# Skipping the zero rows ahead of the first token: a gather of x beside the weights, a later transpose, and another order of blocks on eight cores

## The chip, the cores and the metric

The kernel runs on all 8 cores of one Trainium2 chip, the same program on each, with its own copy of the inputs. Its time is the device time of the slowest core in microseconds.

## What is computed

One decoder layer over 512 tokens of width 1024, in float32: retention and a Conformer-like convolution beside each other, a gated merge, a feed-forward step of selected experts, and a last RMSNorm.

```
h = rms_norm(x, rms_mix_g)
q, k, v, g_ret, u_val, u_gate, gate_a, gate_b = split(h @ w_in)
a = retention_branch(q, k, v, g_ret)       # causal, rotary q and k, decay per head
b = conv_branch(u_val, u_gate)             # causal, 31 taps over the tokens
x = x + (sigmoid(gate_a) * a + sigmoid(gate_b) * b) @ w_out
hn = rms_norm(x, rms_ffn_g)
x = x + peer_ffn(hn, w_query, sub_keys, u_tab, v_tab)   # 8 heads x 16 experts per token
return rms_norm(x, rms_final_g)
```

Each token reads 128 experts of a table with 16384 rows; a row holds the expert's u and v, 8 KB together.

## The kernel before

**Blocks and windows.** The tokens are cut into 8 blocks of 64 (T), one for a core. Retention needs K and V of all earlier tokens, so a core computes over a window of 512 tokens that ends with its own block: `xw`, four tiles of 128 tokens (WT = 4). Where the window reaches ahead of the first token, the host has put rows of zeros. For block b the window has 448 - 64b zero rows; block 0 has 448 of them, block 7 none. Core c computes block c.

**Loads.** SyncE's queue (`sync`, L351 to L383) loads in a fixed order: the last tile of x (half of it by ScalarE's queue), small parameters, the weights of Q (load 0), the two of UV (loads 1 and 2), the rotary table, then the tiles 0 to 2 of x (L358, 512 KB each), constants, and from load 3 on the other weights, 1 MB each, in the order of `LOADS`. Loads 3 and 4 are UG, load 5 is K. Ten slots hold weights; a load that reuses a slot waits until TensorE has done with what was there (`LOAD_AFTER`).

**TensorE.** Its program is a fixed list (`JOBS` numbers it and gives out the PSUM banks). At the head: dummy matmuls, the transposes of the last tile of x, Q, UV (values of the convolution, for the last 96 tokens), the transposes XT of tiles 0 to 2 (`window`), CS (the rotary table spread over partitions), UG (gates of the convolution), K over all 512 tokens, then GR, GA, the scores SC, the products G, the output projections, and the queries QT. `window` transposes a tile in two parts of four; VectorE copies each part to `xT` and multiplies by `g_mix` on the way. K waits for all eight parts (`xT_done`, L492).

**Others.** ScalarE takes the sums of squares of each tile (`squares`), copies CS out, and applies the sigmoid to UG. VectorE does the taps of the convolution and picks the experts. GpSimd rotates K and then issues the gathers of expert rows (L862): 64 tiles of 128 rows, 1 MB each, in 8 buffers, the last two in halves (L872). The first gather needs the first expert indices (`take_experts`, L1160), which come at the end of the chain of projections. For each tile VectorE takes dot products with the u half (L1195), ScalarE a GELU, and TensorE adds up the v half with the weights (L653).

Of the kernel before, what the change touches and what calls it, by code (L numbers as in the profile page):

```python
# [18 lines left out]
P = 128  # L19
CORES = 8  # L20
SEQ = 512
# [19 lines left out]
SNT = SUBS * NT  # L41
TILES = STAGES * SNT
GAP = P
RMS_EPS, LN_EPS = 1e-6, 1e-5
NEG = -3.0e38

# [50 lines left out]


JOBS = [("XT", 2 * WT - 2), ("XT", 2 * WT - 1), ("Q", 0), ("RB", 0), ("UV", 0), ("UV", 1)]
JOBS += [("XT", i) for i in range(2 * WT - 2)] + [("CS", 0), ("CS", 1)] + [("UG", 0), ("UG", 1), ("K", 0), ("K", 1), ("GR", 0), ("GR", 1)]  # L100
JOBS += [("GA", i) for i in range(4)] + [("SC", 0), ("SC", 1)] + [("G", i) for i in range(4)] + [("CM", 0), ("RO", 0)]
JOBS += [("GB", 0), ("CV", 0), ("GB", 1), ("GB", 2), ("YT", 0), ("GB", 3)]
JOBS += [("PA", 0), ("PA", 1), ("PB", 0), ("PB", 1), ("MT", 0), ("MT", 1), ("WO", 0), ("WO", 1)]
# [61 lines left out]
    _used[_b[0]] += 1  # L165


def build(nc, xw, weights, table, keys, consts, params, rowp, rope, out):
    KB = 1024
    base = (nc.sbuf_base + 31) // 32 * 32  # L170

# [80 lines left out]
    spread = more("spread", [P, STAGES, 2, SUBS, 2 * TOKS, RANKS])  # L252
    idx = more("idx", [P, STAGES, SNT], U32)
    last_idx = more("last_idx", [P, 2, 2], U32)
    dots = more("dots", [P, TILES])
    ge = more("ge", [P, TILES])
    wide_w = more("wide_w", [P, Z_SLOTS, 2, (TOKS // 2 + 1) * NT - 1])
# [43 lines left out]
    def sem(name):  # L301
        return ctx.enter_context(nc.semaphore(name))
# [3 lines left out]
    ident_done, cst_in, prm_in, rope_in, rowp_in, key_in = (sem(n) for n in ("ident_done", "cst_in", "prm_in", "rope_in", "rowp_in", "key_in"))  # L306
    x_in = [sem(f"x_in{i}") for i in range(WT)]
    x_right_in, q_left_in = sem("x_right_in"), sem("q_left_in")
    w_in = [sem(f"w_in{i}") for i in range(len(SLOT_KB))]
    row_in = [sem(f"row_in{i}") for i in range(G_SLOTS)]  # L310
    last_v_in = [sem(f"last_v_in{i}") for i in range(2)]
# [38 lines left out]
    @block.sync  # L350
    def _(sp):  # L351
        def load(i):
            if LOAD_AFTER[i] is not None:
                done(sp, LOAD_AFTER[i])
            sp.dma_start(wslot[LOAD_SLOT[i]][:, :], weights[i][:, 0:2 * D]).then_inc(w_in[LOAD_SLOT[i]], 16)

        def load_x(tt):
            sp.dma_start(xr[:, tt, :], xw[tt * P:(tt + 1) * P, :]).then_inc(x_in[tt], 16)  # L358

        sp.dma_start(xr[:, WT - 1, 0:HD], xw[SEQ - P:SEQ, 0:HD]).then_inc(x_in[WT - 1], 16)  # L360
        sp.dma_start(prm[:, :], params).then_inc(prm_in, 16)
        sp.dma_start(wslot[0][:, 0:D], weights[0][:, 0:D]).then_inc(q_left_in, 16)
        sp.dma_start(wslot[0][:, D:], weights[0][:, D:2 * D]).then_inc(w_in[0], 16)
        load(1)
        load(2)
        sp.dma_start(thin_rope[:, :], rope).then_inc(rope_in, 16)
        for tt in range(WT - 1):
            load_x(tt)
        sp.dma_start(cst[:, P:], consts).then_inc(cst_in, 16)
        for i in range(3, 6):  # L370
# [12 lines left out]
        sp.wait_ge(out_done, 16)  # L383

    @block.tensor
    def _(pe):
# [92 lines left out]
        pe.wait_ge(diag_done, 1)  # L479
        end(pe.matmul(b[:, 0:P], ones[:, :], rdiag[:, :], start=True, stop=True))  # L480
        columns("UV", 2, xT[:, :, SEQ - CW:], CW)
        for tt in range(WT - 1):
            window(tt)
        pe.wait_ge(rope_in, 16)
        for w in range(2):
            b = start(("CS", w))
            end(pe.matmul(b, thin_rope[:, 2 * SEQ:], thin_rope[:, w * SEQ:(w + 1) * SEQ], start=True, stop=True))
        columns("UG", 2, xT[:, :, SEQ - CW:], CW)

        load = FIRST_LOAD["K"]  # L490
        weights_in(load)
# [208 lines left out]
    def _(act):  # L700
# [12 lines left out]
            act.activation(junk[:, :], xr[:, tt, :], ACT.Square, accum_out=ssq[:, tt:tt + 1]).then_inc(sq_done, 1)  # L713

        act.dma_start(xr[:, WT - 1, HD:], xw[SEQ - P:SEQ, HD:]).then_inc(x_right_in, 16)
        act.wait_ge(x_right_in, 16)
        squares(WT - 1)
        act.wait_ge(r2_done, 1)
        act.activation(rst3, r2[:, WT - 1:WT], ACT.Sqrt).then_inc(rt3_done, 1)
        for half in range(2):  # L720
            act.activation(x1[half * T:(half + 1) * T, :], xr[T:, WT - 1, half * HD:(half + 1) * HD], ACT.Copy).then_inc(own_done, 1)
        for tt in range(WT - 1):
            act.wait_ge(sq_done, tt + 1)
            squares(tt)
        for w in range(2):
            copy_out(("CS", w), cs[:, w, :]).then_inc(cs_done, 1)
            free(("CS", w), cs_done, w + 1)
        act.wait_ge(ug_done, 1)
        act.activation(wide(sg[:, :, :]), wide(sg[:, :, :]), ACT.Sigmoid).then_inc(sg_done, 1)
        for j in range(2):  # L730
            copy_out(("K", j), kraw[:, j, :]).then_inc(kraw_done, 1)
            free(("K", j), kraw_done, j + 1)
# [90 lines left out]
    @block.gpsimd  # L823
    def _(pool):
        steps = [0]

        def step(ins):
            ins.then_inc(pool_step, 1)
            steps[0] += 1
            return steps[0]  # L830

        pool.memset(ident, 1.0).then_inc(ident_done, 1)
        pool.wait_ge(ident_done, 1)
        pool.affine_select(ident, ident, [[-1, P]], ALU.is_equal, 0.0, base=0, channel_multiplier=1).then_inc(ident_done, 1)
        pool.memset(wide_w[:, :, :, :], 0.0).then_inc(zero_done, 1)
        pool.memset(mean512[:, :], 1.0 / (CH * P)).then_inc(pair_done, 1)
        pool.wait_ge(ident_done, 2)
        for half in range(2):
            pool.tensor_tensor(pair[:, half, :], ident[:, 0:T], ident[:, T:], ALU.add).then_inc(pair_done, 1)

        pool.wait_ge(cs_done, 2)
        for j in range(2):
            pool.wait_ge(kraw_done, j + 1)
            for w in range(2):
                n = step(pool.tensor_tensor(ktmp[:, 2 * j + w, :], kraw[:, j, :], cs[:, w, :], ALU.mult))  # L845
        pool.wait_ge(pool_step, n)
        pool.tensor_tensor(krot[:, 0, :], ktmp[:, 0, :], ktmp[:, 3, :], ALU.subtract).then_inc(krot_done, 1)
        pool.tensor_tensor(krot[:, 1, :], ktmp[:, 1, :], ktmp[:, 2, :], ALU.add).then_inc(krot_done, 1)

        pool.wait_ge(cst_in, 16)  # L850
        done(pool, last_read(LATE_SLOTS))
        pool.wait_ge(pair_done, 3)
        for q in range(2 * TOKS):
            tq = q % TOKS
            pool.tensor_copy(sel[:, :, q * RANKS:(q + 1) * RANKS], bc(pair[:, 0, tq * NT:(tq + 1) * NT], 2, RANKS)).then_inc(sel_done, 1)  # L855

        for g in range(TILES - 2):
            if g % NT == 0:
                pool.wait_ge(idx_done, g // NT + 1)
            if g >= G_SLOTS:  # L860
                done(pool, ("V", g - G_SLOTS))
            pool.indirect_dma_start(rows[:, g % G_SLOTS, :, :].rearrange("p a d -> p (a d)"), None, table,  # L862
                                    bass.IndirectOffsetOnAxis(idx[:, g // SNT, g % SNT:g % SNT + 1], 0)).then_inc(row_in[g % G_SLOTS], 16)

        pool.wait_ge(idx_done, SUBS * STAGES + 1)
        for part in range(2):
            for i in range(2):
                g = TILES - 2 + i
                if part == 0:
                    done(pool, ("V", g - G_SLOTS))  # L870
                arrived = row_in[g % G_SLOTS] if part == 0 else last_v_in[i]
                pool.indirect_dma_start(rows[:, g % G_SLOTS, part, :], None, table.rearrange("n (a d) -> (n a) d", a=2),  # L872
                                        bass.IndirectOffsetOnAxis(last_idx[:, i, part:part + 1], 0)).then_inc(arrived, 16)

    @block.vector
    def _(dve):
# [15 lines left out]
        dve.memset(hs[:, 0, :], 0.0).then_inc(warm_in, 1)  # L892
        dve.memset(ones[:, :], 1.0).then_inc(ones_in, 1)
        dve.memset(eps, RMS_EPS).then_inc(eps_done, 1)
        copied = [0]

        def window(tt):
# [36 lines left out]
            free((job, 0), signal, 1)  # L934

        conv_in("UV", val, val_done)
        for tt in range(WT - 1):
            window(tt)
        conv_in("UG", sg, ug_done)
        dve.wait_ge(sq_done, WT)  # L940
        inverse_square(slice(0, WT - 1))

# [322 lines left out]
    return np.concatenate([parts[name] for name, _ in CONSTS[1:]], axis=1).astype(np.float32)  # L1265


def rotary_tables(core):


    import numpy as np
    inv = (1.0 / (np.float32(10000.0) ** (np.arange(HALF, dtype=np.float32) / np.float32(HALF)))).astype(np.float32)
    pos = np.arange(SEQ, dtype=np.float32) + np.float32(T * (core + 1) - SEQ)
    ang = (pos[:, None] * inv[None, :]).astype(np.float32).astype(np.float64)
    copies = np.tile(np.eye(HALF), (1, H))
    return np.ascontiguousarray(np.concatenate([np.cos(ang).T, np.sin(ang).T, copies], axis=1).astype(np.float32))
# [67 lines left out]
```

## Time and profile before

| | |
|---|---|
| median of 3 runs | 350.03 us (337.86 to 352.41) |
| the profiled execution | 336.85 us |
| its span on the slowest core, core 0 | 335.0 us |
| spans of the other cores | 333.1 to 334.9 us |
| busy on core 0: TensorE, VectorE, GpSimd, ScalarE | 263.5, 182.9, 75.3, 56.2 us |
| moved by DMA on core 0 | 106.89 MB, 319 GB/s |
| of these gathers (queue q0), other loads (q1) | 67.11 MB, 39.10 MB |

The time of an execution is a little more than its longest span. Busy times overlap, and a matmul's end is modelled. Three runs of one kernel lie up to 4% apart, while the cores of one execution end within 2 us.

### The profile page before, as it was taken

To read this page: it belongs to the slowest core of one execution; us is meant where nothing else is said; L and a number is where in the kernel's file an instruction comes from. 1 tells how busy PE (TensorE), PEld (TensorE's weight loads), DVE (VectorE), ACT (ScalarE), POOL (GpSimd) and SP (SyncE) were. 2 spreads that over 40 slices of the span, in tenths; PEclk is the share of its full clock that TensorE was granted. 3 is DMA by queue.
4 is the path that set the end of the run, shared out by engine and by line. 5 is a ranking of instruction groups with operands and counts; after the bars stand their busy time and mean duration, and the time that the engine had idled before them with its cause. 6 is when DMAs were issued, how large, how long until landed. Compare 5 with 4: busy or idle time off the path is not lost.

```text
span 335.0 us, 4603 instructions; the slowest of 8 cores (333.1 to 335.0 us)
## 1 busy us (share of the span) xinstructions
PE 263.5 (79%) x1604; PEld 126.2 (38%) x1604; DVE 182.9 (55%) x694; ACT 56.2 (17%) x113; POOL 75.3 (22%) x98
## 2 busy tenths in 40 slices
PE   8999999999999974858695697496976476676682
PEld 7898443885355542213232232121421121121120
DVE  2231999953222583796536874688533434434453
ACT  4142122123500242220004000030000000000003
POOL 2000053000210071241222244222234223322400
PEclk9999999999999998795879789967598987776878
DMA  7999999999999999999999999999999999999981
GB/s 175 314 330 331 328 335 328 322 335 324 343 332 332 335 341 329 334 315 340 317 335 339 338 336 329 329 330 348 319 316 337 338 331 321 346 335 330 338 282 44
DMA packets 16066, 106.89 MB, mean 319 GB/s; under 512 B 1798, under 2 KB 2310, under 8 KB 3756
## 3 DMA queue, kind: packets, MB, share of 16 engines
q0 software_dynamic: 9504, 67.11, 59.9%
q1 hardware_dynamic: 6252, 39.10, 35.7%
q10 hardware_dynamic: 288, 0.39, 0.4%
q8 instruction: 13, 0.21, 0.2%
q14 instruction: 9, 0.07, 0.1%
HBM read 106.33 MB, written 0.26 MB: 318 GB/s over the span
## 4 chain that ended last, share of the span: by engine, by line
DMA 44%; PE 37%; DVE 10%; issue 3%; SPq 2%; POOL 2%; ACT 1%; POOLq 0%; DVEq 0%; ACTq 0%
DMA rows<-table,idx 34%; PE psum L427 10%; PE psum L653 6%; DMA wslot<-weights 5%; DVE rows L1195 5%; DMA rows<-table,last_idx 5%; PE psum L523 4%; PE psum L497 4%; PE psum L442 3%; PE psum L644 3%; PE psum L415 2%; DVE picked L1140 2%; POOL rows L862 1%; PE psum L548 1%; PE psum L512 1%
## 5 line engine op out<-in xcount | busy, mean ns | idle before, releaser
L1195 DVE SCALAR_TENSOR_TENSOR rows<-rows,psum 128x1024 f32<-128x1024 f32 x64 | 78.1, 1221 | 68.7 <-DMA rows<-table,idx 63.8
L644 PE MATMUL psum<-hsplit,sel 64*128 64x512 f32 x256 | 53.3, 507 | 55.7 <-DVEq L890 55.4
L862 POOL DMA_INDIRECT rows<-table,idx x62 | 58.7, 946 | 152.3 <-PE psum L653 121.0
L653 PE MATMUL psum<-rows,wide_w 128*32 128x512 f32 x512 | 82.6, 773 | 1.7 <-DMA rows<-table,last_idx 1.7
L644 PEld LDWEIGHTS psum<-hsplit,sel 64*128 64x128 f32 x256 | 23.3, 219 | 98.5 <-DVEq L890 89.0
L804 ACT ACTIVATE ge<-dots 128x2 f32<-128x2 f32 (+1 forms) x34 | 6.9, 203 | 161.6 <-DVE rows L1195 161.5
L653 PEld LDWEIGHTS psum<-rows,wide_w 128*32 128x32 f32 x512 | 15.5, 129 | 45.1 <-issue 35.0
L960 DVE SCALAR_TENSOR_TENSOR cacc<-cpad,prm,cacc 128x64 f32<-128x64 f32 x120 | 30.2, 328 | 0.1
L415 PE MATMUL psum<-xT,wslot 128*128 128x96 f32 (+1 forms) x160 | 18.5, 276 | 1.0 <-DMA wslot<-weights 1.0
L415 PEld LDWEIGHTS psum<-xT,wslot 128*128 128x128 f32 x160 | 18.1, 192 | 2.1 <-issue 1.4
L427 PE MATMUL psum<-wslot,hT 128*64 128x512 f32 (+1 forms) x96 | 18.0, 524 | 0.0
L427 PE MATMUL psum<-wslot,hnT 128*64 128x256 f32 x128 | 15.5, 393 | 0.1
L1208 DVE TENSOR_TENSOR wide_w<-ge,gm 128x16 f32<-128x16 f32 (+1 forms) x34 | 6.4, 187 | 16.5 <-ACT ge L804 16.1
L845 POOL TENSOR_TENSOR ktmp<-kraw,cs 128x512 f32<-128x512 f32 x4 | 5.3, 1353 | 42.9 <-ACT kraw L703 42.9
L523 PE MATMUL psum<-scm,xr 128*128 128x256 f32 x64 | 14.0, 379 | 0.0
L497 PE MATMUL psum<-xT,wslot 128*128 128x512 f32 x32 | 13.9, 593 | 0.0
L523 PEld LDWEIGHTS psum<-scm,xr 128*128 128x128 f32 x64 | 12.2, 190 | 1.7
L427 PEld LDWEIGHTS psum<-wslot,hnT 128*64 128x64 f32 x128 | 8.9, 142 | 7.5 <-issue 3.2
L855 POOL CAST sel<-pair 128x64 fp32r<-128x64 f32 x16 | 2.9, 238 | 36.5 <-issue 36.5
L1140 DVE SCALAR_TENSOR_TENSOR picked<-cst,pf,cande 128x54 bf16<-128x54 f32 (+1 forms) x56 | 10.7, 255 | 0.0
L427 PEld LDWEIGHTS psum<-wslot,hT 128*64 128x64 f32 x96 | 6.7, 137 | 9.2 <-issue 8.1
L497 PEld LDWEIGHTS psum<-xT,wslot 128*128 128x128 f32 x32 | 6.0, 190 | 7.2 <-issue 7.2
(186 smaller groups left out, 224.9 us busy)
## 6 DMA issues: line engine op xcount, KB each, us to landing
wslot<-weights SPq DMA_DIRECT2D x33, 1024.0 KB, 23.7
xr<-xw SPq DMA_DIRECT2D x3, 512.0 KB, 15.4
wslot<-weights SPq DMA_DIRECT2D x2, 512.0 KB, 8.2
keyT<-keys SPq DMA_DIRECT2D x1, 1024.0 KB, 15.4
rows<-table,idx POOLq DMA_INDIRECT x62, 18.4
xr<-xw ACTq DMA_DIRECT2D x1, 256.0 KB, 3.5
xr<-xw SPq DMA_DIRECT2D x1, 256.0 KB, 3.4
cst<-consts SPq DMA_DIRECT2D x1, 173.0 KB, 15.5
```

The source lines that it names most:

```text
L415: mm = pe.matmul(b[:, t * n:(t + 1) * n], w[:, c, :], rhs[:, c, :], start=(c == 0), stop=(c == DC - 1))
L427: mm = pe.matmul(b[half * T:(half + 1) * T, 0:n], lhs(c), w[:, q, half * n:(half + 1) * n], start=(c == 0), stop=(c == chunks - 1))
L442: mm = pe.matmul(b[half * T:(half + 1) * T, 0:2 * P], lhs(c), w[:, half * HD + piece * 2 * P:half * HD + (piece + 1) * 2 * P], start=(fres ...
L497: mm = pe.matmul(b, w[:, c, :], xT[:, c, :], start=(c == 0), stop=(c == DC - 1))
L523: mm = pe.matmul(b[:, j * H * T:(j + 1) * H * T], xr[:, mt, c * P:(c + 1) * P], scm[:, mt, :], start=(mt == 0), stop=(mt == WT - 1))
L644: mm = pe.matmul(psum[:, BANK["BC", g][half], :], sel[tok, g % NT, :], hsplit[tok, part, :], start=(part == 0), stop=(part == 1))
L653: mm = pe.matmul(psum[q * 32:(q + 1) * 32, ACC, :], wide_w[:, g % Z_SLOTS, th, NT - 1 - n:NT - 1 - n + T // 2], rows[:, slot, 1, half * HD ...
L804: act.activation(ge[:, batch.start:batch.stop], dots[:, batch.start:batch.stop], ACT.Gelu).then_inc(gelu_done, 1)
L862: pool.indirect_dma_start(rows[:, g % G_SLOTS, :, :].rearrange("p a d -> p (a d)"), None, table, bass.IndirectOffsetOnAxis(idx[:, g // SNT ...
L960: ins = dve.scalar_tensor_tensor(cacc[:, ch, :], src, PR("dww", ch * TAPS + k), cacc[:, ch, :], ALU.mult, ALU.add)
L1140: n_k = step(dve.scalar_tensor_tensor(picked[:, k, 0:n], C("iota")[:, 0:n], pf[:, s, k:k + 1], cande[:, s, 0:n], ALU.is_equal, ALU.mult, a ...
L1195: dve.scalar_tensor_tensor(u, u, 1.0, psum[:, b:b + 2, :].rearrange("p b d -> p (b d)"), ALU.mult, ALU.mult, accum_out=dots[:, g:g + 1]).t ...
```

## The change

Five things change together:

- Tiles 0 to 2 of `xr` are no longer loaded by SyncE's queue. VectorE sets them to zero at the start, and GpSimd gathers their rows from `xw` by a list of row numbers, one indirect DMA for each tile. A zero row's number is 512, out of bounds, and is left out by the bounds check. The list (`xrow`, 128x3) is loaded by ScalarE's queue.
- GpSimd issues these gathers when load 1, the first of UV, has landed.
- TensorE does CS and UG right after UV, and the transposes XT of tiles 0 to 2 after UG, just ahead of K. VectorE takes UG out ahead of copying the XT parts.
- ScalarE copies CS out ahead of the squares, and applies the sigmoid between the squares of tiles 1 and 2.
- Core c computes block `BLOCK[c]`; the host puts the results back in order. Rows gathered are then 0, 384, 0, 320, 64, 256, 128 and 192 on cores 0 to 7.

```diff
+BLOCK = [0, 7, 1, 6, 2, 5, 3, 4]
...
-JOBS += [("XT", i) for i in range(2 * WT - 2)] + [("CS", 0), ("CS", 1)] + [("UG", 0), ("UG", 1), ("K", 0), ("K", 1), ("GR", 0), ("GR", 1)]
+JOBS += [("CS", 0), ("CS", 1), ("UG", 0), ("UG", 1)] + [("XT", i) for i in range(2 * WT - 2)] + [("K", 0), ("K", 1), ("GR", 0), ("GR", 1)]
...
@@ sync
-        for tt in range(WT - 1):
-            load_x(tt)
         sp.dma_start(cst[:, P:], consts).then_inc(cst_in, 16)
...
@@ tensor
         columns("UV", 2, xT[:, :, SEQ - CW:], CW)
-        for tt in range(WT - 1):
-            window(tt)
         pe.wait_ge(rope_in, 16)
         for w in range(2):
             b = start(("CS", w))
             end(pe.matmul(b, thin_rope[:, 2 * SEQ:], thin_rope[:, w * SEQ:(w + 1) * SEQ], start=True, stop=True))
         columns("UG", 2, xT[:, :, SEQ - CW:], CW)
+        for tt in range(WT - 1):
+            window(tt)
...
@@ scalar
         act.dma_start(xr[:, WT - 1, HD:], xw[SEQ - P:SEQ, HD:]).then_inc(x_right_in, 16)
+        act.dma_start(x_row[:, :], xrow).then_inc(x_row_in, 16)
...
+        for w in range(2):
+            copy_out(("CS", w), cs[:, w, :]).then_inc(cs_done, 1)
+            free(("CS", w), cs_done, w + 1)
         for tt in range(WT - 1):
             act.wait_ge(sq_done, tt + 1)
             squares(tt)
-        for w in range(2):
-            copy_out(("CS", w), cs[:, w, :]).then_inc(cs_done, 1)
-            free(("CS", w), cs_done, w + 1)
-        act.wait_ge(ug_done, 1)
-        act.activation(wide(sg[:, :, :]), wide(sg[:, :, :]), ACT.Sigmoid).then_inc(sg_done, 1)
+            if tt == WT - 3:
+                act.wait_ge(ug_done, 1)
+                act.activation(wide(sg[:, :, :]), wide(sg[:, :, :]), ACT.Sigmoid).then_inc(sg_done, 1)
...
@@ gpsimd
+        pool.wait_ge(x_row_in, 16)
+        pool.wait_ge(w_in[1], 16)
+        for tt in range(WT - 1):
+            pool.wait_ge(x_zero_done, tt + 1)
+            pool.indirect_dma_start(xr[:, tt, :], None, xw, bass.IndirectOffsetOnAxis(x_row[:, tt:tt + 1], 0),
+                                    bounds_check=SEQ - 1, oob_is_err=False).then_inc(x_in[tt], 16)
...
@@ vector
+        for tt in range(WT - 1):
+            dve.memset(xr[:, tt, :], 0.0).then_inc(x_zero_done, 1)
...
         conv_in("UV", val, val_done)
+        conv_in("UG", sg, ug_done)
         for tt in range(WT - 1):
             window(tt)
-        conv_in("UG", sg, ug_done)
...
@@ host
+def window_rows(block):
+    row = np.arange(SEQ - P)
+    return np.where(row >= SEQ - T * (block + 1), row, SEQ).reshape(WT - 1, P).T.astype(np.uint32)
```

## Rows read from the trace of the kernel before

**Rows 1.** The page's second section, core 0: GB/s in 40 equal slices

```profile
GB/s 175 314 330 331 328 335 328 322 335 324 343 332 332 335 341 329 334 315 340 317 335 339 338 336 329 329 330 348 319 316 337 338 331 321 346 335 330 338 282 44
```

**Rows 2.** Spans of the cores

```profile
core 0: 335.0 us, clock 0.884
...
core 4: 333.8 us, clock 0.884
```

**Rows 3.** Chain that ended last, core 0: start us, duration us, what

```profile
8.31 17.87 DMA wslot<-weights
...
26.32 7.36 PE psum L415 x64
33.67 13.76 PE psum L497 x32
...
116.61 1.13 POOL rows L862
...
313.85 15.23 DMA rows<-table,last_idx
```

**Rows 4.** Timeline, core 0, 0 to 48 us: start, busy us, engine, line

```profile
0.93 0.27 DVE L892 MEMSET hs<- 128x256 f32 x1 [0.93 <-PEq L1337]
...
5.38 1.53 DVE L902 TENSOR_TENSOR xT<-psum,prm 128x512 f32<-128x512 f32 x2 [4.03 <-PE psum L461]
...
13.93 7.38 PE L415 MATMUL psum<-xT,wslot 128*128 128x96 f32 x64 [0.50 <-DMA wslot<-weights]
...
21.15 2.78 PE L461 MATMUL psum<-cst,xr 128*128 128x128 f32 x24
...
22.05 4.88 DVE L902 TENSOR_TENSOR xT<-psum,prm 128x512 f32<-128x512 f32 x6
...
23.86 1.98 PE L487 MATMUL psum<-thin_rope 32*128 32x512 f32 x4
...
33.71 0.56 DVE L933 TENSOR_TENSOR sg<-psum,rrow 128x384 f32<-128x384 f32 x1 [6.78 <-PE psum L415]
```

**Rows 5.** The page's DMA issues: engine, count, KB each, us to landing

```profile
xr<-xw SPq DMA_DIRECT2D x3, 512.0 KB, 15.4
...
cst<-consts SPq DMA_DIRECT2D x1, 173.0 KB, 15.5
thin_rope<-rope SPq DMA_DIRECT2D x1, 144.0 KB, 13.7
```

**Rows 6.** Timeline of SyncE's queue, core 0

```profile
5.24 2.55 SPq L358 DMA_DIRECT2D xr<-xw  x3
...
91.70 0.33 SPq L378 DMA_DIRECT2D keyT<-keys  x1
```

**Rows 7.** DMA queues, core 0, in 120 to 122, 122 to 124, 124 to 126 us

```profile
q1 hardware_dynamic: 77, 0.58, 78.1%
q0 software_dynamic: 17, 0.14, 21.3%
...
q0 software_dynamic: 51, 0.42, 62.9%
q1 hardware_dynamic: 37, 0.24, 34.9%
...
q1 hardware_dynamic: 16, 0.10, 15.0%
```

**Rows 8.** Windows, 121 to 124 us, core 2 and then core 3

```profile
121.00:124.00 3.00, 1.97 (x18) 1.09 (x14) 2.96 (x20) 1.37 (x3) 2.29 (x3) 1.00 0.99 374
...
121.00:124.00 3.00, 2.09 (x11) 1.24 (x12) 2.76 (x23) 1.53 (x4) 2.45 (x3) 0.74 0.79 218
```

**Rows 9.** Window of core 0 until 91.7 us; last column GB/s

```profile
0.00:91.70 91.70, 88.92 (x519) 61.64 (x520) 50.21 (x178) 26.48 (x42) 11.62 (x26) 1.00 0.98 315
```

**Rows 10.** Timeline of GpSimd, core 4: its first gather of expert rows

```profile
121.54 1.13 POOL L862 DMA_INDIRECT rows<-table,idx  x1 [23.64 <-DVE idx L1160]
```

More of the change, by code:

```diff
@@ L165, with build @@
     _used[_b[0]] += 1
-def build(nc, xw, weights, table, keys, consts, params, rowp, rope, out):
+def build(nc, xw, weights, table, keys, consts, params, rowp, rope, xrow, out):
     KB = 1024
@@ L254, in build @@
     last_idx = more("last_idx", [P, 2, 2], U32)
+    x_row = more("x_row", [P, WT - 1], U32)
     dots = more("dots", [P, TILES])
@@ L308, in build @@
     x_right_in, q_left_in = sem("x_right_in"), sem("q_left_in")
+    x_row_in, x_zero_done = sem("x_row_in"), sem("x_zero_done")
     w_in = [sem(f"w_in{i}") for i in range(len(SLOT_KB))]
@@ L355, in load @@
             sp.dma_start(wslot[LOAD_SLOT[i]][:, :], weights[i][:, 0:2 * D]).then_inc(w_in[LOAD_SLOT[i]], 16)
-        def load_x(tt):
-            sp.dma_start(xr[:, tt, :], xw[tt * P:(tt + 1) * P, :]).then_inc(x_in[tt], 16)
         sp.dma_start(xr[:, WT - 1, 0:HD], xw[SEQ - P:SEQ, 0:HD]).then_inc(x_in[WT - 1], 16)
@@ L1265, in constants, with rotary_tables @@
     return np.concatenate([parts[name] for name, _ in CONSTS[1:]], axis=1).astype(np.float32)
-def rotary_tables(core):
+def window_rows(block):
+    import numpy as np
+    row = np.arange(SEQ - P)
+    return np.where(row >= SEQ - T * (block + 1), row, SEQ).reshape(WT - 1, P).T.astype(np.uint32)
+def rotary_tables(block):
     import numpy as np
     inv = (1.0 / (np.float32(10000.0) ** (np.arange(HALF, dtype=np.float32) / np.float32(HALF)))).astype(np.float32)
-    pos = np.arange(SEQ, dtype=np.float32) + np.float32(T * (core + 1) - SEQ)
+    pos = np.arange(SEQ, dtype=np.float32) + np.float32(T * (block + 1) - SEQ)
     ang = (pos[:, None] * inv[None, :]).astype(np.float32).astype(np.float64)
@@ L1333 @@
     maps = []
-    for core in range(CORES):
-        maps.append({"xw": np.ascontiguousarray(padded[core * T:core * T + SEQ]),
-                     "rope": rotary_tables(core), **shared})
+    for block in BLOCK:
+        maps.append({"xw": np.ascontiguousarray(padded[block * T:block * T + SEQ]), "xrow": np.ascontiguousarray(window_rows(block)),
+                     "rope": rotary_tables(block), **shared})
     nc = bacc.Bacc("TRN2", target_bir_lowering=False, num_devices=1)
-    order = ("xw", "weights", "table", "keys", "consts", "params", "rowp", "rope")
-    args = [nc.dram_tensor(name, maps[0][name].shape, F32, kind="ExternalInput").ap() for name in order]
+    order = ("xw", "weights", "table", "keys", "consts", "params", "rowp", "rope", "xrow")
+    args = [nc.dram_tensor(name, maps[0][name].shape, U32 if name == "xrow" else F32, kind="ExternalInput").ap() for name in order]
     out = nc.dram_tensor("out", (P, HD), F32, kind="ExternalOutput").ap()
@@ L1342 @@
     r = run(nc, maps, core_ids=list(range(CORES)))
-    return np.concatenate([r.results[core]["out"].reshape(2, T, HD).transpose(1, 0, 2) for core in range(CORES)], axis=0).reshape(1, SEQ, D)
+    return np.concatenate([r.results[core]["out"].reshape(2, T, HD).transpose(1, 0, 2) for core in map(BLOCK.index, range(CORES))], axis=0).reshape(1, SEQ, D)
```

## The prediction

> **What bounds the kernel now.** I read the page's second section first: bytes per slice are flat at about 330 GB/s from the third slice to the last but two [rows 1]. The core's DMA engines are the resource that never rests, first with weights, then with gathered expert rows. The profiled execution has a span of 335.0 us on core 0 and the cores end within 2 us of each other; core 4 has 333.8 [rows 2].
>
> A saturated stream doesn't by itself say what an edit is worth, so the chain of waits comes next [rows 3]. It has three parts. Until 26.18 us it is DMA: the first weight load of the gate projection UG lands, issued at 8.31. From 26.32 to 116.61 it is nearly all TensorE: UG, 7.36 us; K, 13.76 us from 33.67; then every projection up to the first expert indices, without one long wait for a weight. From 116.61, when GpSimd issues the first gather, it is DMA again until 329.08. So two things have to be ready near 120 us: the end of the weight stream and the first gather. Whether time can be gained or lost at the front depends on which is later.
>
> The queue view shows how they meet [rows 7]. Between 120 and 122 us the weight queue still moves 0.58 MB and the gather queue 0.14 MB; between 122 and 124 it is 0.24 against 0.42; between 124 and 126 the weight queue has 0.10 MB left. At 330 GB/s the 0.14 MB are 0.4 us, and with a part of the engines still on weights they begin at about 121.0: 4.4 us after the issue at 116.61. Weights left at 121.0 are half of 0.58, 0.24, 0.10 and a small rest, together 0.65 to 0.75 MB, or 2.1 us of the stream. That is all the cover there is. If gathers start later by d, the stream loses d less 2.1 us, and the end moves by about that, since from then on 67 MB of gathers have to pass at the same rate.
>
> **What the change does to the bytes.** The three loads of 512 KB [rows 5] are 1.57 MB on each core, 4.8 us at 330 GB/s. Gathered instead are rows from 448-64b on, for block b: none for blocks 0 and 1, then 64, 128, 192, 256, 320, and all 384 for block 7. Block 7 sits on core 1 and saves nothing; its neighbour core 0 has block 0 and saves 1.57 MB. The time is that of the slowest core, so what matters is core 1, and whether core 0's saving reaches it.
>
> That neighbours share something is seen in one place [rows 8]: from 121 to 124 us core 3 moves 218 GB/s, because it has no gather yet, and core 2 moves 374, where both usually have 330. So a core beside an idle one gains some 40 GB/s. The pair in use moves 660; 1.57 MB are 2.4 us at that rate if they become free for both. Trainium skill, "DMA: Bandwidth & Descriptors", Specifications, puts the limit at 716 GB/s for the two cores of one HBM stack, near 358 each; by that figure the saving would be 2.2 us, and rows 8 agree that the pair has a common limit.
>
> **What it does to the order.** Added at the head are three memsets on VectorE. One of 128x256 took 0.27 us [rows 4]; at four times the size 1.1, bounds 0.5 (half as long, as fixed cost allows) and 1.1; three are at most 3.3 us after 1.35, so done by 4.7, before the first window copy at 5.38 (same rows), which covers them. Without this cover each would cost its length. The index load is one more issue on ScalarE's queue, ahead of squares that wait for x there: nothing. SP loses three issues, 2.55 us [rows 6]; the following weights are issued earlier, but land by the stream, so nothing. GpSimd waits for the first UV load and then issues three gathers of about 1.1 us [rows 3]; behind them stands only the rotation of K, which comes after 33.67 + 6: nothing.
>
> The moved step is what costs. Before, 24 transposes (2.78 us) and their six copies on VectorE (4.88 us, from 22.05) ran between UV and UG, while UG's weights were on their way until 26.18. After, TensorE does UV, then CS (1.98 us), then UG, then transposes, and K waits for all six copies [rows 4]. Let T be the end of UG. VectorE first takes UG out (0.56 us), then copies six times (4.88 us): K begins at T + 5.6. Before it began at T with T = 33.68. Hence K is later by T + 5.6 - 33.7.
>
> On core 0 (no gather bytes) UV ends at 21.3 and CS at 23.4. Between the second UV load and the first UG load stand rope, constants and the load itself, 144, 173 and 1024 KB [rows 5], 1.37 MB or 4.2 us; before, 2.95 MB or 8.9 us, so the second UV load lands at 17.3 and UG's now at 21.5. UG is then bound by TensorE: T = 23.5 + 7.36 = 30.9, K at 36.5, d = 2.8.
>
> On core 1 the gather is issued when the first UV load is in, at 13.9 [rows 4], and with the 4.4 us above its bytes flow from 18.3. The second UV load is in by then. At equal shares the remaining 1.04 MB to UG's first load end at 24.6; the second lands when the total is as before, at 29.4, and TensorE has 3.7 us left behind it: T = 33.1, K at 38.7, d = 5.0. If the gather gets a smaller share, the weights come as on core 0, x lands by 33 at a third of the stream (1.57 MB at 0.11 MB/us from 18.3), and d = 2.8 to 3.3. I take 3.5 for core 1, nearer to the low end, and keep 2.8 and 5.6 (T no earlier than before) as bounds. Trainium skill, same page, Queues, rings and completion order, has each engine go round the queues packet by packet; as x rows are 4 KB and weight rows 8 KB, that is the one-third share, so d = 2.8 to 3.3, and equal shares would give 5.0. No row settles it: between 122 and 124 the gather had 62.9% against 34.9% [rows 7], but there the weight queue was running out.
>
> Nothing behind K takes the delay up: no long DMA wait is in the chain, VectorE's convolution begins after the same copies, and the rotation on GpSimd follows K. So the first gather comes at 116.6 + d.
>
> **Does the weight stream keep up?** Loads wait for slots that TensorE frees, so they are issued later by d too. The thinnest point is at 91.7, when keys are issued [rows 6]: 28 loads, x and the small ones are 31.9 MB, and 315 GB/s for 91.7 us are 28.9 [rows 9]. The backlog of 3.0 MB is 9.1 us, less 3.5 on core 1: covered. On core 0 it is 9.1 - 2.8 - 4.8 = 1.5 us: covered barely, and a gap of 1 to 2 us there is hidden by the larger one before the gathers.
>
> **Sum.** Core 1: d - 2.1 = 1.4 us later, less 0.4 that it gains while core 0 idles for 5 us (40 GB/s for 5 us are 0.2 MB, 0.6 us), so +1.0; bounds +0.3 and +3.5. Core 0: 2.8 us later but with no weights left beside gathers, +0.7. Core 4 bears on the size [rows 2, 10]: its first gather was issued at 121.54, 4.9 us behind core 0's, and yet it ended 1.2 us sooner. So the rule "later start, later end" holds only within about 2 us, and I go no higher. 336.85 us of the profiled execution (335.0 of span, 1.85 around it) become 338.0, a factor of 1.0034. That execution stands 3.8% under the median of 350.03; the runs shown reach from 337.86 to 352.41 with no change at all. On the median the factor gives 351.2.
>
> **Rivals.**
> 1. *The pair's saved bytes reach the slowest core and the delay is free*, as core 4 suggests: -2.4 us, 334.5 of the profiled one. Against: the gap before the gathers is exactly where those bytes were. A gain of over 2% needs 6.7 us, more than the 4.8 us of all x traffic; only several errors of mine at once give that.
> 2. *Full delay*: d = 5.6 on core 1 and loads that run dry as well: +3.5 to +6, 341.5. For: only 2.1 us of cover. Against: core 4.
> 3. *K waits for x.* If the gather's queue gets a small share beside the weights, x lands late on core 1, the transposes start late and every projection behind them. It costs over 2% when d is above 8.8, that is K after 42.5 and x after about 40: 1.57 MB in 22 us, under 22% of the stream. At 15% x lands at 50, d = 18, and the time is 350 against 336.85. Against: 62.9% in the only place where the two queues meet.
> 4. *Zero rows aren't skipped*: the gather reads as much as before on all cores; then all are like core 1, +1 to +3.5.
>
> **How the numbers follow.** Forecast 0.55, rival 1 0.20, rival 2 0.12, rival 3 0.06, rival 4 0.05, a gain above 2% 0.02. Two per cent is about what a measurement of this kernel can tell from none. Slower by over 2%: rival 3 and a little of rival 2, 0.08. Faster: 0.03. Within: 0.89. For the range the ratio goes from 0.993 (rival 1) to 1.013 (rival 2's lower half); on the median that is 347.6 to 354.6, the forecast's own range. As equal runs of this kernel differ by 4%, and a median of few can lie near the lowest one, the lower end is 335.5, the lowest run (337.86) with rival 1's gain.
>
> **What would show it.** In the profile after: UG's matmuls from about 23.5 on core 0 and 24 to 26 on core 1; K's at 36.5 and 37 to 39; the first gather issued at 119.4 and 120 to 122; a slice near 120 us with less than 300 GB/s on core 0; core 0's total smaller by 1.57 MB, core 1's the same; the last gather landed at 329.5 to 331. It is wrong if K starts no later than before, if x lands after 33 us on core 1, if the stream shows no gap on core 0, or if the end moves against the first gather by more than 2 us.

## The result, and the profile after

The changed kernel took 340.12 us (median of 6 runs, 338.74 to 340.71) against 337.17 us of the kernel before (median of 6 runs): a ratio of 1.009, 95% interval 1.0064 to 1.0117. It is slower by 3.0 us, where 1.2 us were forecast (338.0 against 336.85). The median of 350.03 that stood ahead of the prediction held two runs in which the cores of a die had a lower granted clock; ratios here leave such runs out (without those two before's median is 336.42 us, 3.7 us under the changed kernel's), and where a session (a set of runs made together on one chip) left none of a kernel, the cores with a granted clock above 0.87 are compared.

The profiled execution took 339.66 us. Its cores, to be read beside [rows 2]: core 1, with all 384 rows to gather, is now the slowest, and core 0, with none, ends 5.7 us sooner. Core 0 moved 105.32 MB in place of 106.89, and core 1 the same 106.89 as before, as forecast.

```profile
core 0: 332.2 us, clock 0.905
core 1: 337.9 us, clock 0.880
```

The second section of the page (core 1), beside [rows 1]. Slices are 8.4 us. Slice 13 (from 101 us) and slice 16 (from 127 us) fall to 252 and 223 GB/s; before, no slice but the first and the last two was below 314 on core 0.

```profile
GB/s 139 321 341 336 331 339 357 301 326 345 338 311 252 301 318 223 282 348 315 339 346 332 341 336 331 345 332 324 322 335 340 337 338 340 338 330 344 339 363 76
```

The head on core 1, TensorE in the timeline. In order: Q, UV, CS, UG, the 24 transposes, K. The fence after it has the same core before the change.

```profile
11.84 4.87 PE L413 MATMUL psum<-xT,wslot 128*128 128x64 f32 x32 [0.74 <-DMA wslot<-weights]
...
17.04 9.21 PE L413 MATMUL psum<-xT,wslot 128*128 128x96 f32 x64
...
26.18 1.98 PE L483 MATMUL psum<-thin_rope 32*128 32x512 f32 x4
...
28.09 7.38 PE L413 MATMUL psum<-xT,wslot 128*128 128x96 f32 x64
...
35.31 2.94 PE L459 MATMUL psum<-cst,xr 128*128 128x128 f32 x24
...
41.19 15.67 PE L495 MATMUL psum<-xT,wslot 128*128 128x512 f32 x32 [2.95 <-issue]
```

```profile
22.01 2.78 PE L461 MATMUL psum<-cst,xr 128*128 128x128 f32 x24
24.72 1.98 PE L487 MATMUL psum<-thin_rope 32*128 32x512 f32 x4
26.98 7.36 PE L415 MATMUL psum<-xT,wslot 128*128 128x96 f32 x64 [0.28 <-DMA wslot<-weights]
34.18 13.93 PE L497 MATMUL psum<-xT,wslot 128*128 128x512 f32 x32
```

K begins 5.72 us after the end of UG (28.09 + 7.38 = 35.47), as the copies on VectorE have to pass first; 2.95 us of that TensorE stands still. And K takes 15.67 us where it took 13.93. All eight cores of this execution show a K of 15.4 to 16.7 us. The windows tell why: the granted clock is 1.00 (2.4 GHz) until K starts and 0.51, nearly all of it at the lower level of 1.2 GHz, in K's first 3.5 us. The rows are core 0's, from the wait to K's start and from there; the column before the last two is the granted clock.

```profile
31.00:37.20 6.20, 3.16 (x29) 2.92 (x28) 4.71 (x7) 1.57 (x3) 0.00 (x0) 1.00 0.99 334
37.20:40.70 3.50, 3.44 (x4) 1.51 (x5) 3.17 (x14) 0.00 (x0) 0.00 (x0) 0.51 1.00 332
```

The stop does not always do this. In two further executions of the changed kernel (*after_again* and *after_c*, below) 13 of 16 cores had the longer K, and three took 13.97 us after a stop all the same, as core 2 of *after_c*:

```profile
36.80 13.97 PE L495 MATMUL psum<-xT,wslot 128*128 128x512 f32 x32 [3.10 <-issue]
```

Core 1 had a lower clock at its head too: 0.57 from 14 to 22 us, and so UV took 9.21 us and not 7.38. It had waited 0.74 us for Q's weights, but that wait alone does not decide it: core 7 waited 2.05 us for the same weights, had a clock of 1.00 from 12.3 to 23.6 us, and its UV took 7.41. What decides it stays open.

The first gather of expert rows on core 1, after and (second fence) before. It is 8.75 us later. In the same place core 0 went from 116.61 to 122.08.

```profile
126.02 1.00 POOL L869 DMA_INDIRECT rows<-table,idx  x1 [23.62 <-DVE idx L1169]
```

```profile
117.27 1.14 POOL L862 DMA_INDIRECT rows<-table,idx  x1 [23.63 <-DVE idx L1160]
```

What the pair of cores 0 and 1 moves meanwhile, windows 118 to 124 and 124 to 130 us, core 0's two rows first; the last columns are the DMA share and GB/s. Core 0 has run out of weights and has no gather: 127 GB/s, while core 1 rises to 367. Then it is the other way round. Before the change both had 320 to 340 in these stretches.

```profile
118.00:124.00 6.00, 5.09 (x40) 2.78 (x38) 4.47 (x33) 1.81 (x5) 1.62 (x2) 1.00 0.45 127
124.00:130.00 6.00, 4.90 (x36) 2.75 (x36) 5.68 (x38) 2.49 (x4) 4.48 (x5) 1.00 0.92 362
...
118.00:124.00 6.00, 5.33 (x50) 3.38 (x48) 3.51 (x23) 1.82 (x3) 0.00 (x0) 1.00 0.98 367
124.00:130.00 6.00, 5.09 (x32) 2.43 (x30) 4.51 (x32) 2.63 (x5) 3.17 (x4) 1.00 0.40 128
```

Last, the stretch from the first to the last byte of expert rows on core 1, after and then before. It is 203.0 us at 331 GB/s after, with gathers alone in it, and 207.9 us at 327 before, with the tail of the weights in it. So the stretch starts 7.8 us later and is 4.9 us shorter, and its end moves by 2.9 us.

```profile
128.60:331.60 203.00, 146.81 (x878) 48.56 (x878) 120.55 (x459) 22.20 (x56) 60.41 (x64) 0.83 0.99 331
```

```profile
120.80:328.70 207.90, 145.73 (x877) 47.22 (x876) 119.58 (x453) 22.06 (x55) 59.43 (x64) 0.84 0.98 327
```

### The profile page after: what moved, and what is told of

It reads as the page before. It is cut to its first block, busy times and chain, and to the rows that moved or that the text cites. A ratio compares the mean times of both kernels' runs of the same rounds, so it can differ in the third digit from the quotient of the medians.

```text
span 337.9 us, 4611 instructions; the slowest of 8 cores (332.2 to 337.9 us)
## 1 busy us (share of the span) xinstructions
PE 269.1 (80%) x1604; PEld 130.2 (39%) x1604; DVE 185.8 (55%) x697; ACT 56.2 (17%) x113; POOL 78.5 (23%) x101
## 2 busy tenths in 40 slices
DMA packets 16210, 106.89 MB, mean 316 GB/s; under 512 B 1942, under 2 KB 2454, under 8 KB 3900
## 4 chain that ended last, share of the span: by engine, by line
PE 46%; DMA 30%; DVE 15%; issue 4%; ACT 2%; POOL 1%; another core or an unknown queue 1%; POOLq 0%; SPq 0%; DVEq 0%; ACTq 0%
DMA rows<-table,idx 22%; PE psum L425 10%; PE psum L651 7%; PE psum L413 6%; DVE rows L1204 6%; DMA rows<-table,last_idx 5%; PE psum L495 5%; PE psum L521 4%; PE psum L642 3%; PE psum L440 3%; DVE picked L1149 3%; DMA wslot<-weights 3%; PE psum L546 1%; PE psum L510 1%; PE psum L459 1%
## 5 line engine op out<-in xcount | busy, mean ns | idle before, releaser
L642 PE MATMUL psum<-hsplit,sel 64*128 64x512 f32 x256 | 52.6, 502 | 49.1 <-DVEq L897 44.9
L651 PE MATMUL psum<-rows,wide_w 128*32 128x512 f32 x512 | 81.7, 765 | 1.5 <-DVE wide_w L1217 1.2
L642 PEld LDWEIGHTS psum<-hsplit,sel 64*128 64x128 f32 x256 | 22.6, 213 | 93.3 <-DVEq L897 73.4
L651 PEld LDWEIGHTS psum<-rows,wide_w 128*32 128x32 f32 x512 | 15.4, 127 | 43.9 <-issue 31.4
L413 PE MATMUL psum<-xT,wslot 128*128 128x96 f32 (+1 forms) x160 | 21.5, 302 | 0.7 <-DMA wslot<-weights 0.7
L413 PEld LDWEIGHTS psum<-xT,wslot 128*128 128x128 f32 x160 | 21.2, 218 | 1.9 <-issue 1.9
L495 PE MATMUL psum<-xT,wslot 128*128 128x512 f32 x32 | 15.7, 653 | 2.9 <-issue 2.9
L425 PE MATMUL psum<-wslot,hnT 128*64 128x256 f32 x128 | 16.2, 407 | 0.1
L495 PEld LDWEIGHTS psum<-xT,wslot 128*128 128x128 f32 x32 | 6.6, 208 | 11.5 <-issue 11.5
```

Source lines behind the costliest of these rows:

```text
L413: mm = pe.matmul(b[:, t * n:(t + 1) * n], w[:, c, :], rhs[:, c, :], start=(c == 0), stop=(c == DC - 1))
L425: mm = pe.matmul(b[half * T:(half + 1) * T, 0:n], lhs(c), w[:, q, half * n:(half + 1) * n], start=(c == 0), stop=(c == chunks - 1))
L495: mm = pe.matmul(b, w[:, c, :], xT[:, c, :], start=(c == 0), stop=(c == DC - 1))
L642: mm = pe.matmul(psum[:, BANK["BC", g][half], :], sel[tok, g % NT, :], hsplit[tok, part, :], start=(part == 0), stop=(part == 1))
L651: mm = pe.matmul(psum[q * 32:(q + 1) * 32, ACC, :], wide_w[:, g % Z_SLOTS, th, NT - 1 - n:NT - 1 - n + T // 2], rows[:, slot, 1, half * HD ...
```

## The experiments

**The order alone.** The kernel before, with direct loads of all of x ahead of UG's weights and blocks as they were, and only this (VectorE and ScalarE in the matching order):

```
 columns("UV", ...)
-window(0..2)
 CS
 columns("UG", ...)
+window(0..2)
 K
```

> The kernel before with nothing changed but the order: CS and UG ahead of the transposes of tiles 0 to 2, and ScalarE and VectorE in the matching order. x is loaded by SyncE's queue as before, all rows, and core c computes block c. Theory (the order costs): UG waits for its weights until 26.3 as before, K begins 5.6 us after UG's end, near 39.3, and runs its first part at the lower clock, 15.7 us in place of 13.9. The first gather of expert rows comes near 124 in place of 116.6 to 121.5, and the ratio to before is 1.007 to 1.012, as for the whole change. Rival (the gather of x costs, by its slow share or its index load at the head): 0.998 to 1.003 here, since nothing is gathered.

Measured: 1.0305 (1.0272 to 1.0339). It was run again in one session with the changed kernel itself (*after_c*), with the changed kernel without its new placement (*blocks_undone_b*) and with *direct_between_b*, a variant described further below, so that the four can be compared.

> The kernel before with the new order alone, all x loaded directly ahead of UG's weights. Theory: slower than after_c by 3 to 5 us on every core, since UG waits for its weights until 26, which stops TensorE and lowers its clock in UG as well as in K: first gathers 125 to 127 against before's 116 to 118; ratio 1.025 to 1.032. Rival (the gather is the cost): faster than after_c.

> The changed kernel as the measure for the three beside it. Theory: slowest core a heavy one, first gather at 124 to 126, its end 4 to 5 us behind the slowest core of before that kept its clock; ratio to before 1.009 to 1.016.

Measured: order alone 1.0226 (1.0197 to 1.0254), all of the change 1.0099 (1.0067 to 1.0131). The order costs more than the whole loss, and the gather (with the placement, which is told apart below) gives a good half of it back. Core 1 of the order alone shows the two stops:

```profile
27.92 10.42 PE L415 MATMUL psum<-xT,wslot 128*128 128x96 f32 x64 [3.72 <-DMA wslot<-weights]
38.17 2.78 PE L461 MATMUL psum<-cst,xr 128*128 128x128 f32 x24
44.06 15.67 PE L497 MATMUL psum<-xT,wslot 128*128 128x512 f32 x32 [3.10 <-issue]
```

UG waits 3.72 us for weights that stand behind x in the queue, then takes 10.42 us in place of 7.36, since the clock has fallen; and before K the same happens again. With x out of the queue, UG's weights are in when TensorE comes to them: that is what the gather is worth. My first expectation had the wait in UG but not the clock in it, so its range (1.007 to 1.012) ended too low; the second (1.025 to 1.032) was a little too high.

The two sessions differ by more than their intervals. In the first, first gathers at 125.1 to 127.1 us cost 10.2 us against the kernel before, whose cores had a median span of 329.6 us there; in the second, first gathers at 126.4 to 128.9 cost 7.8 us, and before's cores had 333.5. So a late first gather shows more in a session in which the kernel before is quicker. Why the sessions differ stays open.

**Placement.** `BLOCK = [0, 1, 2, 3, 4, 5, 6, 7]` in the changed kernel.

> The changed kernel with core c computing block c; so cores 6 and 7 gather 320 and 384 rows side by side, cores 0 and 1 none. Theory (order): the time is set by TensorE's chain and the ratio stays near that of the whole change, 1.007 to 1.013, with cores 6 and 7 slowest, as core 7 has no partner that leaves it bandwidth. Rival (the placement is what costs or saves): off by more than 0.005 from the whole change, to either side.

> The changed kernel with core c computing block c. Theory (the latest first gather sets the time, whoever the neighbour is): within 0.3% of after_c, first gather of core 7 at 124 to 126. Rival (a neighbour with fewer bytes helps the heavy core): 0.5% or more slower than after_c.

Measured: 1.0128 (1.0095 to 1.0162) in one session and 1.0117 (1.0094 to 1.0139) beside *after_c*'s 1.0099. The medians of the second session are 341.16 and 339.95 us. Two heavy cores side by side (6 and 7) cost at most some tenths of a per cent, and the intervals overlap: an effect of the placement is not shown.

**The old order with the gather.** Transposes ahead of UG again, gather and placement kept.

> The changed kernel with the old order: the gather of x and the order of blocks stay, the transposes of tiles 0 to 2 stand ahead of UG again. Theory (order): cores with few gathered rows are as before or 1 to 2 us ahead of it at the first gather (K near 33), but on core 1 x lands only at 37, so that UG and K behind it start late: K near 46, first gather near 131, and core 1 alone sets the time, 1.015 to 1.025. Rival (pair bandwidth decides, start times don't matter): 0.995 to 1.0.

Measured: 1.0434 (1.0413 to 1.0456), worse than either theory. Core 1 is the slowest. Its x landed at 35.9 us, as expected, but its transposes stood still for 4.60, 2.63 and 2.72 us, CS took 3.78 us in place of 1.98 and UG 9.99 in place of 7.38, so K began at 51.37 and not near 46. That core 1 waits for x was expected; that core 0, which gathers no row at all, waits as well was not. Core 0, transposes tile by tile, UG, K:

```profile
24.36 1.10 PE L459 MATMUL psum<-cst,xr 128*128 128x128 f32 x8 [2.83 <-DMA xr<-xw,x_row]
27.19 1.97 PE L459 MATMUL psum<-cst,xr 128*128 128x128 f32 x8 [1.73 <-DMA xr<-xw,x_row]
30.32 1.97 PE L459 MATMUL psum<-cst,xr 128*128 128x128 f32 x8 [1.17 <-DMA xr<-xw,x_row]
35.93 10.47 PE L413 MATMUL psum<-xT,wslot 128*128 128x96 f32 x64
46.23 13.93 PE L495 MATMUL psum<-xT,wslot 128*128 128x512 f32 x32
```

Its queues from 20 to 34 us (queue, packets, MB, share) explain it, and below them from 24 to 27 us. In the gather's queue q0 are 428 packets with 0.00 MB, and in the 3 us in which both queues had work they are as many as those of the weights, 140 and 140. So a row that the bounds check leaves out moves nothing but still takes its turn beside the weights' packets of 8 KB. The three gathers issued from 15.1 on are reported as landed at 24 to 30 us although they brought nothing.

```profile
q1 hardware_dynamic: 655, 4.79, 98.5%
q0 software_dynamic: 428, 0.00, 1.7%
...
q1 hardware_dynamic: 140, 1.02, 99.4%
q0 software_dynamic: 140, 0.00, 2.6%
```

(The changed kernel has the same picture on its core 0, with 432 packets in q0.) On core 1 of the changed kernel, where rows do move, the share that the prediction left open can be read, 24 to 34 us:

```profile
q1 hardware_dynamic: 304, 2.20, 68.8%
q0 software_dynamic: 306, 1.12, 31.4%
```

The packets are equal in number, 306 and 304, and the bytes are 1.12 against 2.20 MB: rows of 4 KB get 34%, a third. The Trainium skill, "DMA: Bandwidth & Descriptors", Queues, rings and completion order, says that an engine goes round its queues packet by packet; this trace agrees, with 306 against 304. So x lands at 35 to 37 us on the cores with the most rows (1, 3, 5 and 7), and TensorE waits for the last tile on cores 3, 5 and 7, as on core 3 here:

```profile
35.61 1.97 PE L459 MATMUL psum<-cst,xr 128*128 128x128 f32 x8 [2.51 <-DMA xr<-xw,x_row]
```

**The wait ahead of K, filled.** Dummy matmuls whose results nobody reads, between the transposes and K of the changed kernel: 13 of them, then 6.

```
 window(0..2)
+warm(6)
 K
```

> The changed kernel with 13 more dummy matmuls of 128x256 between the transposes of tiles 0 to 2 and K, some 2.9 us in the wait of 3.1 us; their results are never read. Theory (the wait also costs through the clock): the granted clock stays at its upper level at K, K takes 13.9 in place of 15.7 us, and the first gather comes 1.8 us sooner, 120.3 on core 0; ratio 1.004 to 1.008. Rival (the clock falls for another reason, or the time doesn't follow the first gather): K at 15.7 us, ratio 1.009 as for the whole change.

Measured with 13: 1.0202 (1.0172 to 1.0231), where at most 1.008 was expected. K took 13.9 us on all cores, but 13 of them last 5.78 us, more than the wait, so K started 2.3 us late (I had reckoned 0.22 us for each, and one takes 0.44).

> The changed kernel with 6 dummy matmuls (2.7 us at 0.45 each) in the wait of 3.1 us between the transposes and K; 13 of them had overrun the wait by 2.3 us. Theory: K starts when it did, the clock holds, K takes 13.9 in place of 15.7 us, every first gather 1.5 to 1.8 us sooner, and the time 1.2 to 1.8 us under the changed kernel's, ratio to before about 1.004 to 1.010 where the changed kernel has 1.009 to 1.014. Rival (the clock falls through the total of activity, not the wait): K still 15.7 us.

> The changed kernel with 6 dummy matmuls in the wait ahead of K, for a ratio. In the first try K took 13.9 us on every core and the first gathers came at 119.2 to 124.0. Theory: the clock's share is 1.8 us of first gather or 1.2 to 1.8 us of time; ratio 1.003 to 1.007, where the changed kernel has 1.009 to 1.010. Rival (the clock's share is lost later): 1.009.

Measured with 6: 336.23 us on a chip where the cores of before had a median span of 329.45 us; the changed kernel (*after_again*) took 337.08 on one where they had 329.6. With a ratio it was 1.0116 (1.0098 to 1.0135), above what I expected. But that session is one in which before's cores were quick (329.8 us), while they had 333.5 in the session of *after_c*, which gave 1.0099, so the two ratios don't compare. An estimate for the changed kernel at the quick level, across two chips, is 337.08 over 332.64 (the median of the runs of before that this ratio counts), 1.013. With 6 K is at 13.90 us on the heavy core 3, as on all others:

```profile
36.46 2.76 PE L465 MATMUL psum<-hs 128*128 128x256 f32 x12
39.05 13.90 PE L496 MATMUL psum<-xT,wslot 128*128 128x512 f32 x32
122.11 1.00 POOL L870 DMA_INDIRECT rows<-table,idx  x1 [23.62 <-DVE idx L1170]
```

That the stop ahead of K lowers the clock is shown, by 21 of 24 cores with the stop and none of 24 (*warm_gap*, *warm6*, *warm6_b*) with the stop filled, and that it costs K some 1.8 us. That the whole kernel gets this back isn't: across sessions it gained 0.9 us, and the changed kernel wasn't run in the session with the ratio.

> The changed kernel itself, as the measure for its neighbours on this chip. Theory (each core ends a fixed 202 to 205 us after its first expert row moves, so the latest first gather sets the time) and rival (placement: the pair's bandwidth sets it) both have 1.009 to 1.02.

**A late first gather by itself.** The kernel before, with 12 dummy matmuls ahead of K (`warm(12)`), which keep TensorE busy for 5.4 us.

> The kernel before with 12 more dummy matmuls (5.4 us at 0.45 each, TensorE kept busy) ahead of K and nothing else changed. Theory: every first gather is 5.4 us later, the weights have run out 2 us after the old point, so the end moves by 5.4 less 2.1, 3.3 us, ratio 1.008 to 1.012, by TensorE's chain alone. Rival (start times are given back later, as core 4 of the kernel before seemed to show): 0.998 to 1.004.

> The kernel before with TensorE held busy for 5.4 us ahead of K, once more for a ratio. On the cores that kept their clock in the first try the end came 4.3 us later than in before. Theory: ratio 1.010 to 1.014, the cover of a late first gather being only 1 to 2 us. Rival (the delay is given back later): 0.998 to 1.004.

Measured: a median span of 333.3 us (32 cores' spans) against 329.45 us (44) of before, and 333.75 against 329.6 in the first try. Core 3, dummies, K and first gather:

```profile
33.20 5.37 PE L467 MATMUL psum<-hs 128*128 128x256 f32 x24
38.41 13.90 PE L498 MATMUL psum<-xT,wslot 128*128 128x512 f32 x32
...
121.48 1.13 POOL L863 DMA_INDIRECT rows<-table,idx  x1 [23.64 <-DVE idx L1161]
```

K begins 5.05 us after the end of UG, where it began 0.17 us before it, a delay of 5.2 us. It costs 3.9 to 4.1, a factor of 1.012 to 1.013. So the cover is 1.1 to 1.3 us here, and no more is given back later.

**The transposes between the halves of UG.** Their copies then run beside the second half, so that TensorE has no wait. First with direct loads, x between the two UG loads:

```
-load_x(0..2); cst; load(3), load(4), load(5)
+load(3); load_x(0..2); load(4); cst; load(5)
...
+columns("UG", part 0); window(0..2); columns("UG", part 1)
```

CS stands right behind UV, and ScalarE copies it out ahead of the squares.

> The kernel before with x loaded directly by SyncE's queue, now between the two UG loads, the constants behind them, and TensorE's order UV, CS, first half of UG, transposes, second half of UG, K. Theory: the copies of the transposes run beside the second half of UG, no idle stretch of TensorE is left at the head, its clock stays up on all cores and K starts at 33 to 34 on each; first gathers 116 to 118, ratio 0.985 to 0.998, faster than before. Rival (only the bytes of x matter): 1.0, as all bytes are still loaded.

> Direct loads, transposes between the halves of UG. Theory: no stop of TensorE at the head, K at 33 to 34, first gathers 116 to 117, cores that keep their clock end as in before, ratio 0.996 to 1.002. Rival (any move of the transposes costs): 1.005 or more.

Measured: a median span of 329.3 us against before's 329.6 in the first session; then a ratio of 0.9996 (0.9978 to 1.0015), not the gain that I expected at first. The first gathers came at 116.4 to 119.7 us in the second, and core 6 shows the head without a stop:

```profile
23.80 3.81 PE L416 MATMUL psum<-xT,wslot 128*128 128x96 f32 x32
27.44 2.78 PE L462 MATMUL psum<-cst,xr 128*128 128x128 f32 x24
30.06 3.71 PE L416 MATMUL psum<-xT,wslot 128*128 128x96 f32 x32
33.61 13.93 PE L500 MATMUL psum<-xT,wslot 128*128 128x512 f32 x32
```

Earlier gathers brought no time: they overlap with weights that are still coming, and the bytes are the same. Then with the gather of x, which waits for Q's weights (`w_in[0]`) in *gather_between*, for none in *gather_first*:

> The changed kernel with its gather of x issued when Q's weights have landed instead of UV's first, and the transposes between the two halves of UG. Blocks as in the changed kernel. Theory: light cores start K at 33 to 34 as before the change; on the heavy cores (1, 3, 5, 7) the last tile of x lands at 28 to 31 and K starts at 34 to 36; first gathers 116 to 120, ratio 0.99 to 1.003. Rival (bytes matter): below 0.995, the light cores ending 3 to 5 us sooner than the heavy ones as their weights run out sooner.

> The gather issued when Q's weights are in, and the transposes between the halves of UG, once more on a chip where a ratio to before can be formed. Theory: slowest core sets it, a heavy one, with x in at 31 to 33 and its first gather at 120 to 123 against 118 to 121.5 of before's slowest; ratio 1.000 to 1.006; light cores end 5 us sooner than heavy ones. Rival (bytes): below 0.995.

> As gather_between, but the gather of x waits for no weights at all, only for its index list and the zeros. Theory: x lands on the heavy cores near 27, in time for the transposes, yet shares the stream with the weights of Q and UV, which land 1 to 3 us later there; K at 34 to 36 on all cores, the time 0 to 2 us under gather_between's, ratio 0.995 to 1.003. Rival (the early weights are worth more than x): Q and UV start so late on the heavy cores, and the clock falls there, that it is slower than gather_between by 1 us or more.

> Gather of x at once and the transposes between UG's halves, for a ratio. In the first try the light cores' first gathers came at 116 to 118, those of the heavy cores at 120 to 122, and the time was 2.9 us under the changed kernel's on another chip. Theory: ratio 0.998 to 1.004, the heavy cores setting it, the light ones ending 4 to 6 us sooner for nothing. Rival (the pair's bytes count): below 0.995.

Measured: 334.24 and 334.81 us for the one and 334.18 for the other, without a ratio; for *gather_first* then 1.0057 (1.0037 to 1.0076), above the expected 1.004 and the best ratio of those that gather x. Its cores show what sets the time: over six runs the cores with few rows (0, 2, 4, 6) have medians of 326.2 to 327.4 us, below the 329.8 of before's cores, and the heavy ones (1, 3, 5, 7) 330.3 to 332.3. Fewer bytes are worth 2 to 4 us where the first gather isn't late, but the slowest core sets the time. The profiled execution:

```profile
core 5: 331.0 us, clock 0.898
core 6: 325.6 us, clock 0.902
core 7: 331.3 us, clock 0.895
```

On its core 1 the early gather takes from the first weights: UV waits 1.11 us and takes 9.01 us, so K starts at 36.53 and the first gather is issued at 119.61. No version with a ratio beat the kernel before; the best, without a gather of x, is equal to it.

## Why the size was wrong

- **What bounds the kernel**: right. Weights, then TensorE's chain, then gathers; the stream of weights of the kernel before thins out from 121 us on and the first gather decides whether the stream has a gap.
- **d on core 1, taken as 3.5 us with bounds 2.8 and 5.6**: this is the step that failed. It was 8.75: Q started 1.6 us later and took 1.1 us longer, UV 1.8 more, both at the lower clock, less 3.4 us given back at the starts of UV and UG, mainly as no transposes and no late weights stand ahead of UG, then 5.9 for the copies and 1.74 for K. Some of this belongs to this one execution: on core 1 the first gather came at 124.2 in *after_again* and 124.9 in *after_c*, against 126.0 here. On the other heavy cores it came at 123.4 to 124.2, 3.0 to 5.6 us later than on the same cores before, with the wait for x in it.
- **The moved step, K at UG's end plus 5.6**: right in size, 5.7 measured. What I left out is what the stop does to the clock: K takes 1.7 us longer on core 1, and longer on each core of this execution. Core 0, which gathers no row, shows it without the rest: K began at 37.26 where 36.5 was forecast, 3.75 us later than before, and took 1.73 us longer, so d was 5.5 where 2.8 was forecast. The rows ahead of the prediction had no such stop ahead of K; but cores 3, 4 and 7 of before had waited 0.65 to 0.88 us for UG's weights and their UG took 10.6, 10.6 and 9.0 us, and I had seen first gathers on cores 3 and 4 4 to 5 us late without asking why. (Core 2 waited 0.89 us and its UG took 7.36: there too the wait alone doesn't decide.)
- **The share of the gather**: the open question went as rival 3 had it in kind, a third of the stream, but x was later than the 33 us that I worked out, 35 to 37 on the heavy cores. On core 1 the gather was issued at 16.6 and not 13.9. That x lands after 33 us on core 1 was one of the signs of being wrong, and it came: 37.1. TensorE waits for x on cores 3, 5 and 7 by 0.5 to 2.5 us. That is rival 3 in small.
- **The cover of 2.1 us**: wrong too, and it hid part of the first error. With d = 8.75 the prediction's own sum would have given +6.2 us (less 2.1, less 0.4); core 1's end moved by 2.9. The cover isn't one number either: a delay of 8.75 us cost 2.9 here, one of 5.2 us cost 3.9 to 4.1 in *delay_k_b*, in a session in which before was quicker, and why stays open. A reading that fits core 1 is that the end is the later of two, all bytes at some 330 GB/s, or the first expert row's arrival plus 203 us. Before the change the second stood at 120.8 + 203 = 323.8, 4.9 us ahead of the first at 328.7; after, it is 128.6 + 203 = 331.6. The 203 is core 1's own measurement, and no run tests this rule apart; in the changed kernel's profile the stretch is 202 to 205 us.
- **Core 4 as a witness for a cheap delay**: wrong reading. Its expert rows began at 123.4 us, while its last weights still came, until about 124.5, so its delay lay within the cover. I let it lower the forecast; *delay_k_b* shows the price beyond that point.
- **The weight stream**: forecast as covered on core 1, with 9.1 us of backlog. It ran thin between 101 and 110 us, 244 GB/s where it was 344, as SyncE's queue waited 21.0 us for a slot that K gives free, in place of 13.4. No cost of its own shows, as the last weights (125.8) still came ahead of the first expert row (128.6). Core 1, before and then after:

```profile
101.00:110.00 9.00, 8.71 (x78) 5.47 (x76) 1.69 (x4) 0.72 (x2) 0.00 (x0) 1.00 1.00 344
...
101.00:110.00 9.00, 8.27 (x66) 4.75 (x66) 2.39 (x5) 0.77 (x2) 1.40 (x8) 1.00 0.79 244
```

- **The gap on core 0**: right, 127 GB/s from 118 to 124 us. Its saving of 1.57 MB reached core 1 only as 367 GB/s in those 6 us, about 0.2 MB.
- **Head (memsets, index load), placement, zero rows skipped**: the memsets took 0.91 us each and ended at 4.57, ahead of the first copy as said; no run takes them or the index load out. The placement is undecided within some 0.4%. The bytes of zero rows are left out, their packets are not.
- **The sum itself** has slips: 0.6 us of gain is entered as 0.4, +1.0 becomes the 1.15 between 336.85 and 338.0, and d = 18 gives some 352 us by the prediction's rule, not 350. None decides the outcome.

So the mechanism was right, a later first gather that costs more than the cover gives back, and the term d was too small by more than half, with a missed fall of the clock and a late x in it; that the time was not further off is luck, as the cover was too small as well.

## What to carry to other kernels

Bytes taken from a saturated stream are worth time only if what comes next in the stream is ready sooner too; here the first gather waits for TensorE's chain, so fewer bytes made a gap. Before moving a step on TensorE behind another, ask what its consumer's consumer does: a stop of up to 3.1 us cost itself and, on 21 of 24 cores, some 1.8 us more through the lower clock, and cutting a neighbour in two to cover it cost nothing. Work that is skipped by index isn't skipped in the queue.

## What the runs showed of the hardware

- A gather of rows that are all out of bounds moves 0.00 MB in 428 to 432 packets beside weights of 8 KB rows, packet for packet with them (140 and 140 in 3 us), and three such gathers issued at 15 to 19 us are reported as landed at 24 to 31 us.
- Two queues with work got equal numbers of packets (306 and 304 in 10 us), so 34% and 66% of the bytes at rows of 4 and 8 KB.
- After a stop of TensorE of up to 3.1 us in an otherwise busy stretch K took 15.4 to 16.9 us in place of 13.9 on 21 of 24 cores, with a granted clock of 0.51 in its first 3.5 us on core 0; on three it took 13.97. With 2.8 us of dummy matmuls in the stop K took 13.90 to 13.97 on all 16 cores.
- A core whose neighbour moved 127 GB/s reached 367.
- The same kernel before took 337.0 us in one session and 332.8 in another on one chip, so ratios hold only within a session.
